# Low parts written over their raw weight slots, six high slots, splits four chunks ahead

**Trace summary.** How to read it: one execution, slowest core, us unless ns; L and a number is a source line. 1 busy time by engine, 2 the same in 40 slices (tenths; PEclk the granted TensorE clock), 3 DMA queues, 4 the chain that set the end, 5 groups by cost and what they waited for, 6 DMA issues and landing times.

```text
span 1773.1 us, 21411 instructions
## 1 busy us (share of the span) xinstructions
PE 1634.2 (92%) x8119; PEld 1363.0 (77%) x8119; DVE 1319.5 (74%) x1128; ACT 1036.2 (58%) x846; POOL 14.5 (1%) x35
## 2 busy tenths in 40 slices
PE   5997799998799777999999999999999999999985
PEld 5986688886697766887887887887878878878864
DVE  6975445445697545887888888888888888888874
ACT  4535243434453433776776766767767767767752
POOL 3000000000000000000000000000000000000000
PEclk9997799998899677999999999999999999999998
DMA  9431355553343114998997998998999989989940
GB/s 288 143 120 47 100 168 191 190 172 114 98 140 124 43 47 146 370 369 291 380 366 277 378 371 295 371 349 304 368 344 318 373 326 337 364 312 345 372 176 24
DMA packets 203022, 439.17 MB, mean 248 GB/s; under 512 B 12056, under 2 KB 31072, under 8 KB 202976
## 3 DMA queue, kind: packets, MB, share of 16 engines
q1 hardware_dynamic: 197040, 437.32, 69.2%
q10 hardware_dynamic: 5936, 1.21, 0.4%
HBM read 437.46 MB, written 1.05 MB: 247 GB/s over the span
## 4 chain that ended last, share of the span: by engine, by line
PE 77%; DVE 12%; ACT 5%; issue 5%; ACTq 0%; DVEq 0%; POOL 0%; POOLq 0%
PE bank L1129 23%; PE bank L1130 22%; PE bank L1131 22%; DVE wlo L721 3%; ACT whi L649 3%; PE bank L1199 2%; PE bank L1124 1%; PE bank L1403 1%; DVE uTl L757 1%; PE bank L1257 1%; PE bank L1453 1%; DVE scores L854 1%; DVE work L1059 1%; ACT work L480 1%; DVE work L752 1%
## 5 line engine op out<-in xcount | busy, mean ns | idle before, releaser
L721 DVE TENSOR_TENSOR wlo<-raw,whi 128x2048 fp32r<-128x2048 f32 x415 | 945.9, 2290 | 263.0 <-ACT whi L649 145.7
L649 ACT ACTIVATE whi<-raw 128x2048 fp32r<-128x2048 f32 x341 | 652.4, 1916 | 173.2 <-PE bank L1131 173.2
L1129 PE MATMUL bank<-whi,uTh 128*128 128x512 f32 (+1 forms) x1312 | 524.2, 400 | 19.7 <-DVE uTl L757 17.0
L1130 PE MATMUL bank<-wlo,uTh 128*128 128x512 f32 (+1 forms) x1312 | 512.5, 391 | 0.0
L1131 PE MATMUL bank<-whi,uTl 128*128 128x512 f32 (+1 forms) x1312 | 512.3, 390 | 0.0
L1129 PEld LDWEIGHTS bank<-whi,uTh 128*128 128x128 f32 x1312 | 249.2, 190 | 78.9 <-DVE uTl L757 14.5
L1131 PEld LDWEIGHTS bank<-whi,uTl 128*128 128x128 f32 x1312 | 249.2, 190 | 52.7
L1130 PEld LDWEIGHTS bank<-wlo,uTh 128*128 128x128 f32 x1312 | 249.5, 190 | 50.1 <-issue 1.7
L1129 PE MATMUL bank<-whi,hTr 128*128 128x512 f32 x552 | 218.2, 395 | 8.5 <-DVE hTr L920 5.1
L499 ACT ACTIVATE whi<-raw 128x2048 fp32r<-128x2048 f32 x74 | 141.5, 1912 | 141.1 <-PE bank L1131 139.6
L1130 PE MATMUL bank<-wlo,hTr 128*128 128x512 f32 x552 | 216.7, 393 | 0.0
(11 more groups left out here) (203 smaller groups left out, 1225.3 us busy)
## 6 DMA issues: line engine op xcount, KB each, us to landing
raw<-in_w_exp_gate_dram SPq DMA_DIRECT2D x112, 1024.0 KB, 7.1
raw<-in_w_exp_up_dram SPq DMA_DIRECT2D x112, 1024.0 KB, 6.8
raw<-in_w_exp_down_dram SPq DMA_DIRECT2D x112, 1024.0 KB, 7.0
raw<-in_w_in_dram SPq DMA_DIRECT2D x28, 1024.0 KB, 5.5
raw<-in_w_ffn_gate_dram SPq DMA_DIRECT2D x11, 1024.0 KB, 5.0
raw<-in_w_ffn_up_dram SPq DMA_DIRECT2D x11, 1024.0 KB, 4.9
raw<-in_w_ffn_down_dram SPq DMA_DIRECT2D x11, 1024.0 KB, 4.8
raw<-in_w_out_dram SPq DMA_DIRECT2D x8, 1024.0 KB, 5.0
```

The lines of the kernel that those rows point to most:

```text
L649: nc.scalar.activation(whi[:, s % SPLIT, :], raw[:, s % RAW, :], ACT.Copy).then_inc(hi_a, 1)
L721: return V.tensor_tensor(wlo[:, n % SPLIT, :], raw[:, n % RAW, :], whi[:, n % SPLIT, :].bitcast(F32), ALU.subtract).then_inc(lo_ready, 1)
L1129: T.matmul(o, sth, mvh, start=start, stop=False)
L1130: T.matmul(o, sth, mvl, start=False, stop=False)
```

**Starting point.**

- time, median of three: 1778.92 us
- time of the profiled execution: 1774.83 us
- span of the profiled execution: 1773.1 us
- TensorE busy: 1634.2 us, 92%
- VectorE busy: 1319.5 us, 74%
- ScalarE busy: 1036.2 us, 58%
- DMA, mean over the span: 248 GB/s
- high parts (415 chunks): 652.4 + 141.5 us of ScalarE, 1.9 us each
- low parts (415 chunks): 945.9 us of VectorE, 2.3 us each

**Reference program.**

```python
for i in range(DEPTH):
    u = rmsnorm(h, mix_norm_gain[i])
    z = u @ w_in[i]
    ...
    h = h + jnp.concatenate([a_out, r_out], axis=-1) @ w_out[i]
    u = rmsnorm(h, ffn_norm_gain[i])
    j = i // 2
    if i % 2 == 0:
        h = h + swiglu(u, w_ffn_gate[j], w_ffn_up[j], w_ffn_down[j])
    else:
        h = h + moe_swiglu(u, w_router[j], w_exp_gate[j], w_exp_up[j], w_exp_down[j])
    u = rmsnorm(h, ple_norm_gain[i])
    h = h + (p[i] @ w_ple[i]) * jax.nn.sigmoid(u @ w_ple_gate[i])
return rmsnorm(h, final_norm_gain)

def moe_swiglu(u, w_router, w_gate, w_up, w_down):
    ...
    for e in range(N_EXPERTS):
        out = out + gate[:, e:e + 1] * swiglu(t, w_gate[e], w_up[e], w_down[e])
```

**Patch.** The low part of a chunk is written over its raw slot: `wlo` is a second name for the memory of `raw`. With the three low slots gone there are six slots of high parts. A raw slot can then be loaded again only once TensorE has used the chunk, so SyncE waits for `consumed`, with the same counts. In the experts ScalarE and VectorE split chunk n + 4 at step n.

```diff
--- before.py
+++ after.py
@@ -35,7 +35,8 @@
 HALF = KT // 2
 CHUNK = HALF * NC
 RAW = 7
-SPLIT = 3
+SPLIT = 6
+LEAD = 4
 FFR = (DFF + NC - 1) // NC
 EXR = DEX // NC
 OVER = (2 * SEQ) // (P + 1)
@@ -130,9 +131,10 @@
         def sems(name, n):
             return [sem(f"{name}{i}") for i in range(n)]
 
+        raw_at = (nc.sbuf_base + 31) // 32 * 32
         raw = sb("raw", [P, RAW, CHUNK])
+        wlo = nc.alloc_sbuf_tensor_at("wlo", [P, RAW, CHUNK], F32R, offset=raw_at)
         whi = sb("whi", [P, SPLIT, CHUNK], F32R)
-        wlo = sb("wlo", [P, SPLIT, CHUNK], F32R)
         h = sb("h", [P, TT, D])
         un = sb("un", [P, TT, D])
         uTh = sb("uTh", [P, KT, SEQ], F32R)
@@ -364,14 +366,14 @@
             for n, key in enumerate(STATIC):
                 src = source(key)
                 if n >= RAW:
-                    sp.wait_ge(lo_ready, n - RAW + 1)
+                    sp.wait_ge(consumed, n - RAW + 1)
                 sp.dma_start(as_k(raw[:, n % RAW, :], src.shape[1]), src).then_inc(filled[n % RAW], 16)
 
 
             def expert(i, e):
 
                 for n, (kind, r, hf) in enumerate(EXP_ORDER):
-                    sp.wait_ge(lo_ready, i * EXP_LOADS + (NSTATIC + n - RAW + 1))
+                    sp.wait_ge(consumed, i * EXP_LOADS + (NSTATIC + n - RAW + 1))
                     if kind == "d":
                         r0 = r * NC + hf * 2 * P
                         src = w_exp_down[0, bass.ds(e, 1), r0:r0 + 2 * P, :]
@@ -390,7 +392,7 @@
                 expert(i, sp.value_load(item_expert[0:1, bass.ds(i, 1)], min_val=0, max_val=NE - 1))
             for k, key in enumerate(TAIL):
                 src = source(key)
-                sp.wait_ge(lo_ready, n_items * EXP_LOADS + (NSTATIC - RAW + k + 1))
+                sp.wait_ge(consumed, n_items * EXP_LOADS + (NSTATIC - RAW + k + 1))
                 sp.dma_start(as_k(raw[:, (NSTATIC + k) % RAW, :], src.shape[1]), src).then_inc(filled[(NSTATIC + k) % RAW], 16)
 
 
@@ -653,7 +655,7 @@
                 act.wait_ge(etmp_ready, i * 2 + (q + 1))
                 nc.scalar.activation(uTeh[:, 4 * q:4 * q + 4, :], uTe[:, 4 * q:4 * q + 4, :], ACT.Copy).then_inc(euh_ready, 1)
 
-            for n in range(SPLIT):
+            for n in range(LEAD):
                 hi(n, 0)
             act.wait_ge(rdiff, 1)
             nc.scalar.activation(gexp, gdiff, ACT.Exp).then_inc(rexp, 1)
@@ -679,13 +681,13 @@
                     if n == EXP_LOADS - 1:
                         act.wait_ge(y_half, i + 1)
                         nc.scalar.activation(ye[:, 0:NC], bank(5), ACT.Copy).then_inc(y_a, 1)
-                    hi(n + SPLIT, i)
+                    hi(n + LEAD, i)
                     if n == LAST_UP:
                         tokens_hi(i + 1, 1)
             act.wait_ge(hacc, n_items * 4 + 1)
             act.dma_start(fgain, final_norm_gain.rearrange("(a d) -> a d", a=1).to_broadcast([P, D])).then_inc(fgain_in, 16)
 
-            tail_hi = [SPLIT]
+            tail_hi = [LEAD]
             def gate_in(n):
                 for k in range(tail_hi[0], len(TAIL)):
                     hi(k, n_items)
@@ -718,7 +720,7 @@
 
             def lo_part(n):
 
-                return V.tensor_tensor(wlo[:, n % SPLIT, :], raw[:, n % RAW, :], whi[:, n % SPLIT, :].bitcast(F32),
+                return V.tensor_tensor(wlo[:, n % RAW, :], raw[:, n % RAW, :], whi[:, n % SPLIT, :].bitcast(F32),
                                        ALU.subtract).then_inc(lo_ready, 1)
 
             def lo_upto(m):
@@ -1088,7 +1090,7 @@
                         tokens(i + 1, 0)
                         turn_lo(r)
                     if n < EXP_LOADS - 1:
-                        lo(n + SPLIT, i)
+                        lo(n + LEAD, i)
                     if n == LAST_UP:
                         tokens(i + 1, 1)
                         tokens_lo(i + 1)
@@ -1098,9 +1100,9 @@
                     dve.wait_ge(comb, i * 4 + (j + 1))
                     hv_ = h[:, t, n * NC:(n + 1) * NC]
                     V.tensor_tensor(hv_, bank(COMBINE_BANKS[j]), hv_, ALU.add).then_inc(hacc, 1)
-                lo(EXP_LOADS - 1 + SPLIT, i)
+                lo(EXP_LOADS - 1 + LEAD, i)
             dve.wait_ge(hacc, n_items * 4 + 1)
-            ple(1, lambda: [lo(k, n_items) for k in range(SPLIT, len(TAIL))], lambda n: None)
+            ple(1, lambda: [lo(k, n_items) for k in range(LEAD, len(TAIL))], lambda n: None)
 
             norm_stats(6)
             dve.wait_ge(fgain_in, 16)
@@ -1131,7 +1133,7 @@
                 return T.matmul(o, stl, mvh, start=False, stop=stop)
 
             def parts(n, k):
-                return as_k(whi[:, n % SPLIT, :], k), as_k(wlo[:, n % SPLIT, :], k)
+                return as_k(whi[:, n % SPLIT, :], k), as_k(wlo[:, n % RAW, :], k)
 
             def arrived(key):
```

**After the run.** Run time stayed within half a per cent, down by 0.29%.

| | before | after |
|---|---|---|
| time, median of 20 runs each | 1773.61 us | 1768.53 us |
| time of the profiled execution | 1774.83 us | 1767.86 us |
| span of the profiled execution | 1773.1 us | 1766.1 us |

The ratio is 0.9971 with a 95% interval of 0.9962 to 0.9980: faster by 5.1 us, between 3.5 and 6.7 us. The median of 20 runs of the kernel before lies 5.3 us under the median of three that stood ahead of the prediction.

What follows compares the result with a forecast made beforehand. TensorE, busy 295.53 of 300 us, was taken to bound the expert stage, not the splits. The terms, 0 at an expert's end and 1.9 us at the router, summed to +2 us, so 1781 us, range 1772 to 1796 us.

Steps and rivals of the forecast that it cites:

- none of TensorE's idle time in the experts is a wait for a low part: Experts: TensorE is busy 295.53 of 300 us; splits could return at most some 15 us, none of it such waits.
- the wait for the copy of `ye`: End of an expert: TensorE waits 1.22 us behind a high part that a free slot would not start sooner; counted 0.
- a fourth subtraction ahead of the router: VectorE before the router: four subtractions instead of three hold the router back by 1.9 us, once.
- the sum: Whole kernel: 0 for the wait at an expert's end and 1.9 us at the router, together +2 us.
- seven chunks between memory and TensorE: Loads in the experts: seven chunks of reserve where there were ten, expected to hold.
- the strongest way to a slower end: Experts: loads can't refill within the smaller reserve; 9 us at the start, 17 us in all, 1796 us.
- the row with two loads: Profile row in the experts, read as two loads landing within 6.98 us.
- 11.2 us from issue to low part: Experts: 6.98 us for two loads to land, 1.9 for the high part and 2.3 for the low part.
- 18 us of reserve: Experts: six chunks at the mean pace, set against 11.2 us for loading and splitting.
- The base: Time given for the kernel before, 1778.92 us, a median of three runs, on which the forecast was built.

Runs made afterwards that it cites:

- the two halves alone: Kernel after with only the six high slots (splits three chunks ahead), ratio 0.9992; or only the splits four ahead (ScalarE held to four high slots), ratio 0.9991.

**Why the prediction was wrong.**

The forecast was 1781 us, 2 us slower than the 1778.92 us given, and the kernel became 5.1 us faster (ratio 0.9971, 0.9962 to 0.9980). The main cause of the gain is this. ScalarE makes the high part of each weight chunk and VectorE the low part. Before the change TensorE was held up by VectorE at three places of an expert, twice for a low part and once for the product of the hidden activations. Six high slots and a split one chunk earlier make these results ready in time: one expert takes 127.77 us instead of 128.59 us, 6.6 us from the first chunk of the experts to the end. With the low parts written in place alone an expert took 128.58 us; with six high slots added but the splits still three chunks ahead 128.15 us; with the splits four chunks ahead but ScalarE held as if there were only four high slots 128.19 us.

- **That none of TensorE's idle time in the experts is a wait for a low part, so that faster splits return nothing.** This is the step that failed; the forecast had 0 us for the experts, and they gave 6.6 us. I had read only what the matmuls waited for. The weight loads, which run ahead of the matmuls, waited 15 times and 6.0 us for low parts before the change, and never after it. Their waits cost TensorE 0.16 us at the fifth chunk of seven experts and 0.33 us at the last up projection of all eight, without a row for the matmuls.
- **That the only steady idle time a split touches is the wait for the copy of `ye` (an expert's output) at its end, and that it stays.** The second half held: TensorE waited 9.8 us in eight experts for that copy before and 9.9 us after, because the high part ahead of it starts after a token copy and not after the freeing of a slot. The first half failed: the wait ahead of the last transposition (0.44 us in each expert, 3.5 us in all) was in the rows of the waits, named after the hidden product. The change gave back 0.25 us of it per expert net. I did not follow that product back to the low part that stood before it in VectorE's program, nor that low part to ScalarE's wait for a slot. The same reading that I made for `ye` would have found it. The trace shows the product starting only as a low part of 2.29 us ends that belongs to a later chunk. The page "TensorE: Matmul & The Clock Gate" of the Trainium skill (section "Architectural detail: the array is 16× 32×32, not 1× 128×128") says that ScalarE and VectorE take their instructions strictly in order. The trace agrees.
- **That a fourth subtraction ahead of the router costs 1.9 us, and that this is all.** It cost 1.8 us at the matmul that counts the router's selection (its wait grew from 2.8 to 4.6 us) and 2.0 us up to the gathering of the first expert's tokens; moved behind the router, it cost nothing. What the sum left out is what the delay set off: the gathering and the first chunk then took 2.5 us less, as TensorE's granted clock was 1.00 from 684 to 692 us instead of 0.90 and 0.68. With the delay removed the gain was gone too: the span was 1766.6 us against 1766.1 us, and the ratio of times 0.9968 against 0.9971. So where the sum had +2 us, this pair of traces has 1.97 - 2.53 = -0.56 us; the second term was missing from the sum.
- **That seven chunks between memory and TensorE are enough.** Held: with the in-place writing alone the experts were 0.1 us faster than before, where the strongest way to a slower end had 17 us. The high parts waited 5.6 us in all for down-projection loads after the change, on ScalarE, and no matmul or weight load of the experts waited for a low part. One reading behind this step was wrong: the 6.98 us of the row with two loads is the time from the first issue to the end of the second issue, 6.6 us later, and not their landing. The two landed 6.8 and 4.8 us after their issues, so the 11.2 us from issue to low part that were set against 18 us of reserve come out nearly the same.
- **The base.** The time of 1781 us was built on a median of three runs. Over 20 runs the kernel before has 1773.61 us; of the 12.5 us between forecast and result 5.3 us come from that and 7.2 us from the effect. Both were needed to leave the range of 1772 to 1796 us.

What stays open: the matched traces give 6.9 us, the medians 5.1 us (3.5 to 6.7), and for the two halves alone the traces give 3.6 and 3.7 us from the logits on, the ratios of times about 1.5 us each (at most 3.4 us), with intervals that still hold 1. So the halves are told apart by the traces of the experts, where one expert is like the next to 0.1 us, and not by the times of the kernel. In all five kernels with in-place writing the ratio gives 1.0 to 2.2 us less gain than the trace has from the logits on. A cost of this size ahead of the router would explain it. It isn't shown: the same matmuls ahead of the router differed by up to 8.0 us between profiled executions, executions of the kernel after lie between 1764.2 and 1772.6 us, and the in-place writing alone had a ratio of 1.0007 (0.9995 to 1.0018), which does not exclude it.

**What to carry to other kernels.**

Where an engine feeds the bounding one in a fixed program order, its mean load says little: VectorE was 86% busy in the experts (258.6 of 300 us), had time to spare, and still came late three times per expert: once because its extra duties came in a row, and twice because ScalarE, which feeds it, had waited for a high slot (once with an activation of its own behind the wait). Read the waits of the weight loads too, and follow each small wait back through the program of the engine that ended it, down to the buffer that held the whole chain. In experts whose TensorE is already 98% busy, three delays of 0.2 to 0.4 us that come eight times made up most of the gain from there on, 6.6 us. An overlay that costs no time (here the low part in its raw slot) is worth what the room is used for, not what it does itself.

**What the runs showed of the hardware.**

In these six traces a delay of 2.0 us behind the router's logits went with a higher clock at the start of the experts. Before the change the 32 gathering matmuls start at 678.3 us at half speed (granted clock 0.50, one each 0.21 us) and switch to full speed (1.00, one each 0.11 us) after 5.4 us. After a wait of 2.25 us for the tokens the first chunk runs at half speed again (0.43 us from one matmul to the next instead of 0.23 us) until 690.7 us. With the gathering 2.0 us later behind the same logits, the full speed came 3.4 to 3.5 us after its start and was kept through the same wait. The rise itself did not move: in all six executions it came 18.3 to 18.4 us after the start of the last matmul of the logits. The delay pushed more of the gathering behind it, and put the first chunk later. That held in both kernels with the delay and in none of the four without it (the kernel before among them), although the absolute times of these six executions differed by up to 8 us. The granted clock of 0.50 and 1.00 fits the two spacings of 0.43 and 0.23 us. The page "TensorE: Matmul & The Clock Gate" of the Trainium skill (section "Part 1: The HAM clock gate") says that the gate passes half or all of the pulses according to how busy the array has lately been. Each of these kernels was traced once, so how often it comes out otherwise is not known.
